# One tile of a depthwise convolution moved from TensorE to GpSimd

## The edit

Tile 1 is no longer convolved on TensorE. GpSimd does it, after its old work: for each group of four taps one product of four overlapping slices of `UP` with four broadcast tap columns, and one sum into a running 128x4x256 sum; at the end the four parts are folded and the bias is added. The products go by turns into two buffers that lie unused in this stage. TensorE keeps tiles 3, 5 and 7, and the order of its mean sums is changed to suit.

```diff
-    PE_TILES, PE_BANKS, RSLOTS = (1, 3, 5, 7), (7, 4, 5, 3), 3
+    PE_TILES, PE_BANKS, RSLOTS = (3, 5, 7), (7, 4, 5), 3
+    POOL_TILE, POOL_TAPS = 1, 4
...
+    pool_sum = carve(acc[:].rearrange("p a b -> p (a b)"), len(PE_TILES) * STEPS * P, [POOL_TAPS, S])
...
                 pe.wait_ge(blocks_ready, at + 1)
                 pe.wait_ge(up_in[at % RSLOTS], 16 * SHIFTS * (at // RSLOTS + 1))
-                if at == 3:
-                    pe.wait_ge(glued, 6)
...
             convolve(0)
             convolve(1)
-            convolve(2)
             pe.wait_ge(tapped, 3)
             mean(0, first=True)
             mean(2)
             mean(4)
+            pe.wait_ge(pool_tapped, 1)
+            mean(POOL_TILE)
             pe.wait_ge(pe_moved, 2)
-            mean(1)
             mean(3)
-            convolve(3)
-            pe.wait_ge(pe_moved, 3)
             mean(5)
+            convolve(2)
             pe.wait_ge(tapped, 4)
             mean(6)
-            pe.wait_ge(pe_moved, 4)
+            pe.wait_ge(pe_moved, 3)
             mean(7, last=True).then_inc(made, 1)
...
+            pool.wait_ge(glued, POOL_TILE + 1)
+            groups = list(range(0, TAPS, POOL_TAPS))
+            for n, j in enumerate(groups):
+                taps_now = min(POOL_TAPS, TAPS - j)
+                dst = pool_sum if n == 0 else (silu, hid)[n % 2][:].rearrange("p a b s -> p (a b) s")
+                if n >= 3:
+                    pool.wait_ge(pool_added, n - 2)
+                one = UP[:, POOL_TILE, j + 1:j + 1 + S]
+                windows = bass.AP(tensor=one.tensor, offset=one.offset, ap=[list(one.ap[0]), [1, taps_now], [1, S]])
+                c = j * KT + POOL_TILE
+                w = vec[:, c // HALF, ds(c % HALF, taps_now, step=KT)]
+                pool.tensor_tensor(dst[:, 0:taps_now, :], windows, bc(w, 2, S), ALU.mult).then_inc(pool_made, 1)
+                if n:
+                    pool.wait_ge(pool_made, n + 1)
+                    if n >= 2:
+                        pool.wait_ge(pool_added, n - 1)
+                    pool.tensor_tensor(pool_sum[:, 0:taps_now, :], pool_sum[:, 0:taps_now, :], dst[:, 0:taps_now, :],
+                                       ALU.add).then_inc(pool_added, 1)
+            pool.wait_ge(pool_added, len(groups) - 1)
+            pool.tensor_tensor(pool_sum[:, 0:2, :], pool_sum[:, 0:2, :], pool_sum[:, 2:4, :], ALU.add)\
+                .then_inc(pool_added, 1)
+            pool.wait_ge(pool_added, len(groups))
+            pool.tensor_tensor(pool_sum[:, 2, :], pool_sum[:, 0, :], pool_sum[:, 1, :], ALU.add).then_inc(pool_added, 1)
+            pool.wait_ge(pool_added, len(groups) + 1)
+            pool.tensor_scalar(CA[:, POOL_TILE, :], pool_sum[:, 2, :], vb[:, 16 + POOL_TILE:17 + POOL_TILE], None, ALU.add)\
+                .then_inc(pool_tapped, 1)
```

More of the change, by code:

```diff
@@ L2455, in _program @@
         sem("c_conv_used"), sem("c_pe_moved"))
+    pool_made, pool_added, pool_tapped = sem("c_pool_made"), sem("c_pool_added"), sem("c_pool_tapped")
     up_out, up_in = pool_dma_sem("c_up_out"), [pool_dma_sem(f"c_up_in{r}") for r in range(RSLOTS)]
```

## The program it belongs to

```python
def conformer_conv(h, w1, b1, w_dw, b_dw, ln_g, ln_b, w2, b2):
    a, gt = jnp.split(h @ w1 + b1, 2, axis=-1)
    u = a * jax.nn.sigmoid(gt)
    u = causal_depthwise_conv(u, w_dw, b_dw)      # 31 taps, each channel by itself
    u = jax.nn.silu(layer_norm(u, ln_g, ln_b))
    return u @ w2 + b2

def causal_depthwise_conv(x, w, b):
    k = w.shape[0]
    out = lax.conv_general_dilated(
        x, w[:, None, :].astype(x.dtype), window_strides=(1,), padding=[(k - 1, 0)],
        dimension_numbers=('NWC', 'WIO', 'NWC'), feature_group_count=x.shape[-1])
    return out + b
```

## The kernel as it stood

| what | value |
|---|---|
| time, median of 3 runs | 1506.84 us (1501.27 to 1508.82) |
| the profiled execution's own time | 1504.81 us |
| its span | 1503.1 us |
| PE (TensorE) busy | 1404.0 us, 93% of the span |
| DVE (VectorE) busy | 763.0 us, 51% |
| ACT (ScalarE) busy | 247.4 us, 16% |
| POOL (GpSimd) busy | 257.3 us, 17% |
| mean of a GpSimd product, line 2356, 128x384 | 1144 ns |

### One profiled run, no edit

The page is one execution under the profiler, slowest core; times in us unless marked ns, Lnnn a source line. Parts: engine busy times, 40 slices in busy tenths (PEclk is TensorE's granted clock), DMA queues, the critical chain, the costliest instruction groups (busy, mean ns, idle before and its releaser), DMA issues. The chain is left out here.

```text
span 1503.1 us, 18882 instructions
## 1 busy us (share of the span) xinstructions
PE 1404.0 (93%) x7621; PEld 1037.6 (69%) x7621; DVE 763.0 (51%) x1304; ACT 247.4 (16%) x528; POOL 257.3 (17%) x341
## 2 busy tenths in 40 slices
PE   6999998977767999999999999999998999999997
PEld 1877656534434888778888888777775877777775
DVE  3468676321223577853453103788744963444432
ACT  3121212100001211322344101000002022100001
POOL 5097010000001000643445203000003000000000
PEclk9999999998888999999999999999999999999999
DMA  9986669899999588947764444999843643454440
GB/s 348 323 284 240 218 264 378 334 415 416 418 418 355 185 291 274 305 126 167 178 160 129 152 140 152 335 334 336 305 173 110 184 119 112 140 168 157 156 135 29
DMA packets 176023, 355.56 MB, mean 237 GB/s; under 512 B 7273, under 2 KB 137008, under 8 KB 158528
## 3 DMA queue, kind: packets, MB, share of 16 engines
q1 hardware_dynamic: 166720, 313.64, 58.8%
q0 software_dynamic: 9216, 40.70, 9.2%
HBM read 352.57 MB, written 1.74 MB: 236 GB/s over the span
## 5 line engine op out<-in xcount | busy, mean ns | idle before, releaser
L1768 PE MATMUL PS<-HT,ring 128*128 128x256 f32 x1152 | 260.0, 383 | 0.1
L1768 PEld LDWEIGHTS PS<-HT,ring 128*128 128x128 f32 x1152 | 216.6, 191 | 37.2 <-issue 8.5
L2575 PE MATMUL PS<-ring,hid 128*128 128x512 f32 x320 | 143.5, 592 | 0.0
L2575 PEld LDWEIGHTS PS<-ring,hid 128*128 128x128 f32 x320 | 60.8, 190 | 60.3 <-issue 58.4
L2569 PE MATMUL PS<-HT,ring 128*128 128x256 f32 x464 | 101.6, 379 | 0.0
L2569 PEld LDWEIGHTS PS<-HT,ring 128*128 128x128 f32 x464 | 87.8, 190 | 11.8
L1256 PE MATMUL PS<-ring_extra,slot_rows 128*32 128x256 f32 x592 | 58.3, 443 | 28.0 <-DMA ring_extra<-in_expert_w_gate 17.4
L1943 PE MATMUL PS<-ring,y_T 128*128 128x256 f32 x384 | 83.3, 379 | 0.0
L1943 PEld LDWEIGHTS PS<-ring,y_T 128*128 128x128 f32 x384 | 72.9, 190 | 9.9
L1523 DVE TENSOR_TENSOR X<-X,PS 128x1024 f32<-128x1024 f32 x14 | 17.1, 1222 | 119.6 <-PE PS L1307 119.6
L2598 PE MATMUL PS<-ring,half_sums 128*128 128x256 f32 x288 | 68.1, 379 | 0.0
(11 more groups left out here) (590 smaller groups left out, 2155.5 us busy)
## 6 DMA issues: line engine op xcount, KB each, us to landing
ring<-in_hy_w_in SPq DMA_DIRECT2D x40, 1024.0 KB, 7.6
ring_extra<-in_w_ada SPq DMA_DIRECT2D x24, 1024.0 KB, 8.1
ada_stage<-in_ada_w POOLq DMA_DIRECT2D x24, 1024.0 KB, 7.3
ring<-in_ffn_w_gate SPq DMA_DIRECT2D x22, 1024.0 KB, 5.6
ring<-in_ffn_w_up SPq DMA_DIRECT2D x22, 1024.0 KB, 6.0
ring<-in_ffn_w_down SPq DMA_DIRECT2D x22, 1024.0 KB, 5.9
ring_extra<-in_expert_w_gate SPq DMA_DIRECT2D x20, 1024.0 KB, 18.9
ring_extra<-in_expert_w_down SPq DMA_DIRECT2D x18, 1024.0 KB, 25.6
```

The lines of the kernel that those rows point to most:

```text
L1768: mm = pe.matmul(dst, w[:, k, half * P:(half + 1) * P], HT[:, k, :], start=(k == 0), stop=(k == KT - 1))
L2575: mm = pe.matmul(PS[:, 4 + 2 * i + h, :], hid[:, par, f, i * P:(i + 1) * P], w[:, f, h * 512:(h + 1) * 512], start=first and f == 0, stop= ...
```

## Expected

VectorE's chains were taken to bound the stage: 48 us plus GpSimd's 35 us, less edge overlap, end 31 us later; 2 to 3 us saved on TensorE offset 2 to 3 us of clock loss, giving 1538 us, range 1521 to 1549.

## Timing with the edit

Change in run time: +1.6%.

| what | before | after |
|---|---|---|
| time, median of 4 runs | 1506.41 us (1501.27 to 1508.82) | 1529.51 us (1526.17 to 1531.07) |
| ratio to before, 95% interval | | 1.0156 (1.0133 to 1.0180) |
| span of the profiled execution | 1503.1 us | 1529.4 us |
| VectorE busy | 763.0 us | 790.4 us |
| GpSimd busy | 257.3 us | 294.0 us |

The kernel became slower by 23.1 us. TensorE has 64 matmuls less, GpSimd is busy 36.7 us longer, as it should be, and VectorE is busy 27.4 us longer although its work is the same 1304 instructions. That is the first sign of waiting: in this profile an instruction that has started and is held up counts as busy.

What follows compares the result with a forecast made beforehand.

Steps and rivals of the forecast that it cites:

- VectorE is the busiest engine of the stage.: Between 1174 and 1222 us VectorE's tile chains follow one another at 0.40 us an instruction, each reading two SBUF operands.
- GpSimd needs 35 us.: GpSimd's added eight products, seven sums and three small steps take 35 us, starting at about 1174.3 us.
- They take turns, and VectorE gets one 0.40 us instruction in per GpSimd instruction.: In the stage, VectorE and GpSimd alternate by whole instructions, about one 0.40 us VectorE instruction per GpSimd instruction.
- It is pairs with two operands in SBUF on VectorE's side that exclude each other.: A VectorE instruction reading two SBUF operands and a GpSimd product exclude each other for whole instructions; an earlier product lasted 2.47 us.
- The two loads add, and the chains end 31 us later.: 48 us of VectorE chains and 35 us of GpSimd, less some edge overlap, end near 1253 us rather than 1222.
- One convolution less on TensorE saves 2 to 3 us.: Taking one 3.66 us convolution out of TensorE's tail would by itself save 2 to 3 us.
- 2 to 3 us if TensorE's clock drops while idle.: TensorE, idle while it waits, may drop its clock, adding 2 to 3 us.
- The third gate is late and stalls TensorE, and the last gate, its copies and the convolution move by 31 us.: A late third gate stalls TensorE's pointwise product; last gate, copies and convolution move by the chains' 31 us.
- The forecast of 31 us: The whole kernel takes 31 us more, after the 2 to 3 us saved and the 2 to 3 us for TensorE's clock.

## Afterwards

### Why the prediction was right

The main cause: VectorE's multiply-adds and closing sums, which read two operands in SBUF, and GpSimd's products and sums, which read SBUF, exclude each other for whole instructions, and so do VectorE's tensor_scalar starts from SBUF to SBUF. So GpSimd's 35 us were added nearly whole to VectorE's chains, which had next to nothing to spare. With VectorE's running sums in PSUM and nothing else of GpSimd's or VectorE's arithmetic changed, the kernel took 1501.56 us instead of 1529.51 us (before it: 1506.41 us, and 1505.80 us beside that run).

The direction and the turns held; some steps and sizes did not:

- *VectorE is the busiest engine of the stage.* Not quite: from 1174 to 1222 us of the kernel before, TensorE was busy 48.0 us and VectorE 47.2 us, and the chain of waits ran through TensorE. But VectorE was close behind. In the kernel without GpSimd's products and sums the last tile's copies were there 4.50 us after their issue (1221.40 to 1225.90 us); by that, an estimate, they were there at about 1225.8 us before the change, 1.3 us ahead of the last convolution at 1227.04 us. A delay of VectorE beyond 1.3 us had to lengthen the stage.
- *GpSimd needs 35 us.* From its second product at 1183.46 us to its end at 1217.26 us are 33.8 us, and about 1.7 us of the first product come ahead of that, from the end of VectorE's 13 multiply-adds on: 35.5 us. In the kernel with the sums in PSUM, where nothing stopped it, it ran from 1174.19 to 1208.33 us, 34.1 us.
- *They take turns, and VectorE gets one 0.40 us instruction in per GpSimd instruction.* From the first closing sum of tile 0 on, yes: a multiply-add took 2118 ns at the median, about one GpSimd instruction. Ahead of that, no: while VectorE issued its 13 multiply-adds back to back, GpSimd did not get in at all, and its first product lasted 6.82 us.
- *It is pairs with two operands in SBUF on VectorE's side that exclude each other.* True for the multiply-adds (19.4 us of the growth) and the closing sums (3.2 us). The other 5.1 us fell on the three tensor_scalar starts, which read one tensor and write SBUF; the prediction had no separate term for them.
- *The two loads add, and the chains end 31 us later.* This step was too large. The chains' stretch grew by 27.7 us. The prediction took only some 4 us of overlap (48 and 35 us from 1174.3 would end at 1257; it said 1253). In fact VectorE's turns were nearly free for GpSimd: of 48.1 us of chain work, 5.3 us ran before GpSimd got in and 35.1 us after it ended (1217.26 to 1252.33), so about 7.7 us of it fitted into GpSimd's time.
- *One convolution less on TensorE saves 2 to 3 us.* In the kernel without GpSimd's products and sums the stage, from the second gate to the first subtraction of the mean, was 1.5 us shorter (56.98 us instead of 58.46), because the last convolution then waited for its copies. Its whole time had a ratio of 0.9978 (0.9962 to 0.9993), which is 1.1 to 5.7 us.
- *2 to 3 us if TensorE's clock drops while idle.* The last convolution took 5.32 us instead of 3.66, at a granted clock of 0.71 as the mean from 1253 to 1260 us, after 5.7 us of idleness: 1.7 us.
- *The third gate is late and stalls TensorE, and the last gate, its copies and the convolution move by 31 us.* The gate came at 1218.58 us, and the pointwise product waited 9.71 us for it. That wait is a symptom; VectorE carried the chain. The last convolution started at 1253.58 us, 24.2 us later than before if the 2.35 us by which the stage began late are taken off. One term was missing here: it started 7.0 us after the last gate (1246.58 us), and in the kernel without products and sums 9.1 us after it (1216.84 us), so quicker copies gave back 2.1 us. Why they were quicker was not tested.

These terms add up: 27.7 us, less 1.3 that VectorE had to spare, less 2.1 for the copies, plus 1.7 for the clock are 26.0 us, and the stage grew by 25.7 us. The medians differ by 23.1 us, and the interval of the ratio is 20.0 to 27.1 us, so the profiled stage agrees with it. The forecast of 31 us was some 8 us above the medians' difference; about 3 us of that are the overlap taken too small, and the rest is in the tail and in the spread of the runs.

The Trainium skill (SBUF — State Buffer, "Who interferes with whom") says that a VectorE instruction with two SBUF inputs contends with a GpSimd instruction that reads SBUF and not with one that only writes it. These runs agree with both halves: with GpSimd writing memsets in place of its products and sums, 17 multiply-adds took 6.80 us; beside products and sums, 26.22 us. The Trainium skill (VectorE: DVE Perf Modes, "What auto-detection actually checks") says that the two-port mode needs source and destination in SBUF. The times here fit that: a tensor_scalar start took 0.55 us beside GpSimd with its result in PSUM, and up to 1.97 us beside the memsets with it in SBUF.

What stays open is why a row of VectorE instructions back to back kept GpSimd out for up to 5 us, while later each engine let the other in after every instruction. It was the same in three kernels: the first GpSimd instruction, issued just behind the second gate, lasted 6.82 us, 5.96 us with groups of two taps, and 5.85 us where it was the only one. No run here was made to settle it.

### What to carry to other kernels

Before moving elementwise work to an idle GpSimd, look at what VectorE does at that time, not at how busy GpSimd is: if VectorE sets the pace or has as little to spare as the 1.3 us here, and reads two operands in SBUF or runs a tensor_scalar from SBUF to SBUF, GpSimd's time is added to its chain. If one of VectorE's operands can lie in PSUM, here the running sums in two banks that could be freed, both engines run at full speed. Finer GpSimd instructions shorten each wait but hardly the sum of the waits: with groups of two taps the stage lasted 83.5 us instead of 84.1.

### What the runs showed of the hardware

- Where nothing held it up, a GpSimd product with one operand broadcast took 1.90 us for 128x1024 and a sum of two full operands 2.35 us (kernel with the sums in PSUM); a memset of 128x2048 took 1.81 us.
- A VectorE multiply-add that slipped in between two GpSimd instructions made these hardly longer: a product and a sum took 2.08 and 2.41 us with turns taken and 1.90 and 2.35 us with VectorE's running sums in PSUM.
- VectorE multiply-adds with the running sum in PSUM keep the pitch that they have in SBUF: 17 in 6.75 us against 6.81 us.
